# Dense matmuls of a two-layer decoder step: 1,152 moving columns in three matmuls, low weights in two

### What is the reference?

```python
def mlp(h, w_up, w_down):
    return jnp.square(jax.nn.relu(h @ w_up)) @ w_down      # 1024 -> 4096 -> 1024

for layer in range(DEPTH):                                  # DEPTH = 2
    hp, hs = rmsnorm(xp, norm_mix_g[layer]), rmsnorm(xs, norm_mix_g[layer])
    # even: pooling | differential attention (paged past K/V); odd: short convolution | dilated windows
    yp, ... = mixer(hp, w_in, w_out, ...)                   # proj = h @ w_in; ...; y = concat @ w_out
    ys, ... = mixer(hs, w_in, w_out, ..., past)
    xp, xs = xp + yp, xs + ys
    xp = xp + mlp(rmsnorm(xp, norm_mlp_g[layer]), w_up[layer], w_down[layer])
    xs = xs + mlp(rmsnorm(xs, norm_mlp_g[layer]), w_up[layer], w_down[layer])
```

### Which lines change?

The high and the low activations of an operand lie in one tensor, `a_two` and `b_two`. A step now has 5 matmuls: the high weights go over columns 0 to 383 of the high part, over columns 384 to 575 of both parts (192 and 192 in one matmul), and over columns 0 to 383 of the low part; the low weights go over columns 0 to 383 and, in a matmul of 192 columns, over columns 384 to 575 of the high part. The low activations' last 192 columns so end in PSUM columns of their own (`acc_y`). VectorE copies them to SBUF and adds them to `acc_x`, with a wait behind each of the two, before the tile is taken out as before.

```diff
-        acc_h = halves[0:2]
+        CUT = 384
+        ACC0 = 512 - CUT
+        acc_n = [t[:, ACC0:ACC0 + N] for t in acc]
+        acc_x = [t[:, 512:512 + N - CUT] for t in acc]
+        acc_y = [t[:, 512 + N - CUT:512 + 2 * (N - CUT)] for t in acc]
...
+        a2, b2 = (t[:, :].rearrange("p (m k n) -> p m k n", m=2, n=N) for t in (a_two, b_two))
...
+        lo_part = at("lo_part", W_S + 6656, N - CUT)
...
-            def dense(group, n_groups, m_hi, m_lo, ready, ready_base, hook=None, peel=False):
+            def dense(group, n_groups, m, ready, ready_base, hook=None, peel=False):
...
-                            for n, (w, m) in enumerate(((whi_v, m_hi), (whi_v, m_lo), (wlo_v, m_hi))):
-                                for h in range(2):
-                                    last = pe.matmul(acc_h[s][:, h, :], w[s][:, k, :], m[:, k, NH * h:NH * h + NH],
-                                                     start=(k == 0 and n == 0), stop=(k == KT_N - 1 and n == 2))
+                            wh, wl = whi_v[s][:, k, :], wlo_v[s][:, k, :]
+                            left, right = acc[s][:, ACC0:512], acc[s][:, 512:512 + 2 * (N - CUT)]
+                            pe.matmul(left, wh, m[:, 0, k, 0:CUT], start=(k == 0), stop=False)
+                            pe.matmul(right, wh, m[:, :, k, CUT:N], start=(k == 0), stop=False)
+                            pe.matmul(left, wh, m[:, 1, k, 0:CUT], start=False, stop=False)
+                            pe.matmul(left, wl, m[:, 0, k, 0:CUT], start=False, stop=(k == KT_N - 1))
+                            last = pe.matmul(acc_x[s], wl, m[:, 0, k, CUT:N], start=False, stop=(k == KT_N - 1))
...
+            def whole(G, q):
+                dve.tensor_copy(lo_part[:, :], acc_y[q % 2]).then_inc(lo_copied, 1)
+                dve.wait_ge(lo_copied, G * 4 + (q + 1))
+                dve.tensor_tensor(acc_x[q % 2], acc_x[q % 2], lo_part[:, :], ALU.add).then_inc(acc_sum, 1)
+                dve.wait_ge(acc_sum, G * 4 + (q + 1))
...
                     for q in range(4):
                         dve.wait_ge(tile_done, G * 4 + (q + 1))
+                        whole(G, q)
...
-                    dve.tensor_tensor(dst, acc_h[q % 2], r_h, ALU.mult).then_inc(acc_free, 1)
+                    dve.tensor_tensor(dst, acc_n[q % 2], rnorm[:, :], ALU.mult).then_inc(acc_free, 1)
...
-                    dve.tensor_tensor(dp[:, :, 0:L0], rl(a0), rl(rnorm[:, 0:NH]), ALU.mult)
-                    dve.tensor_tensor(dp[:, :, L0:32], rl(a1[:, 0:SEQ - NH]), rl(rnorm[:, NH:SEQ]), ALU.mult)
-                    dve.tensor_tensor(dst[:, SEQ:N], a1[:, SEQ - NH:NH], rnorm[:, SEQ:N], ALU.mult).then_inc(acc_free, 1)
+                    a_ = acc_n[q % 2]
+                    dve.tensor_tensor(dp, rl(a_[:, 0:SEQ]), rl(rnorm[:, 0:SEQ]), ALU.mult)
+                    dve.tensor_tensor(dst[:, SEQ:N], a_[:, SEQ:N], rnorm[:, SEQ:N], ALU.mult).then_inc(acc_free, 1)
```

More of the change, by code:

```diff
@@ L170, in build @@
         x = at("x", W_X, KT_N * N)
-        a_hi, a_lo = at("a_hi", W_A, KT_N * N, F32R), at("a_lo", W_A + KT_N * N, KT_N * N, F32R)
-        b_hi, b_lo = at("b_hi", W_B, KT_N * N, F32R), at("b_lo", W_B + KT_N * N, KT_N * N, F32R)
+        a_two, b_two = (at(n, w, 2 * KT_N * N, F32R) for n, w in (("a_two", W_A), ("b_two", W_B)))
         xk = tiles(x, 8)
-        ahk, alk, bhk, blk = (tiles(t, 8) for t in (a_hi, a_lo, b_hi, b_lo))
+        ahk, alk, bhk, blk = (tiles(t, 8, first) for t in (a_two, b_two) for first in (0, KT_N))
+        a2, b2 = (t[:, :].rearrange("p (m k n) -> p m k n", m=2, n=N) for t in (a_two, b_two))
         raw = [at(f"raw{i}", W_RAW + 2048 * i, 2048) for i in range(2)]
@@ L314, in build @@
         q_zero, rtok_ready = sem("q_zero"), sem("rtok_ready")
+        lo_copied, acc_sum = sem("lo_copied"), sem("acc_sum")
         def tok_cols(v, g, c):
@@ L625, in mlp @@
                 G0, fa, fb = t0 // 4, 8 * (1 + 2 * L), (8, 48)[L]
-                dense(lambda i: i + G0, 2, ahk, alk, a_ready, fa, hook=mean_square(1 + 2 * L), peel=True)
-                dense(lambda i: i + (G0 + 2), 2, bhk, blk, b_ready, fb)
+                dense(lambda i: i + G0, 2, a2, a_ready, fa, hook=mean_square(1 + 2 * L), peel=True)
+                dense(lambda i: i + (G0 + 2), 2, b2, b_ready, fb)
                 with pe.Fori(1, 4) as c:
-                    dense(lambda i: c * 4 + (i + G0), 2, ahk, alk, a_ready, fa)
-                    dense(lambda i: c * 4 + (i + (G0 + 2)), 2, bhk, blk, b_ready, c * 8 + fb)
+                    dense(lambda i: c * 4 + (i + G0), 2, a2, a_ready, fa)
+                    dense(lambda i: c * 4 + (i + (G0 + 2)), 2, b2, b_ready, c * 8 + fb)
             def token_major(T, kb, g):
@@ L754, in _ @@
             pe.wait_ge(x_ready, 8)
-            dense(lambda i: i, 1, ahk, alk, a_ready, 0, hook=mean_square(0), peel=True)
+            dense(lambda i: i, 1, a2, a_ready, 0, hook=mean_square(0), peel=True)
             pe.wait_ge(s_hist, 32)
@@ L762, in _ @@
             rows_of(0)
-            dense(lambda i: i + 1, 3, ahk, alk, a_ready, 0)
+            dense(lambda i: i + 1, 3, a2, a_ready, 0)
             pe.wait_ge(acc_free, 2 + T_AB + 16)
@@ L843, in _ @@
             pe.wait_ge(SS[0]["fin_d"], 1)
-            dense(lambda i: i + T_OA // 4, 2, bhk, blk, b_ready, 0)
+            dense(lambda i: i + T_OA // 4, 2, b2, b_ready, 0)
             mlp(0, T_M0)
-            dense(lambda i: i + T_CD // 4, 3, ahk, alk, a_ready, 16, hook=mean_square(2), peel=True)
+            dense(lambda i: i + T_CD // 4, 3, a2, a_ready, 16, hook=mean_square(2), peel=True)
             pe.wait_ge(acc_free, 2 + T_CD + 12)
@@ L884, in _ @@
             for g in range(3):
-                dense(lambda i: i + (T_CD // 4 + 3 + 3 * g), 3, ahk, alk, a_ready, 16,
+                dense(lambda i: i + (T_CD // 4 + 3 + 3 * g), 3, a2, a_ready, 16,
                       hook=conv_rows if g == 0 else None, peel=(g == 0))
@@ L967, in _ @@
             pe.wait_ge(SS[1]["fin_d"], 1)
-            dense(lambda i: i + T_OC // 4, 2, bhk, blk, b_ready, 40)
+            dense(lambda i: i + T_OC // 4, 2, b2, b_ready, 40)
             mlp(1, T_M1)
@@ L1040, in evac @@
                 def evac(G, i, q):
-                    dst = proj[:, ds(i * (4 * N) + (4 * group0 + q) * N, N)].rearrange("p (h c) -> p h c", h=2)
-                    dve.tensor_tensor(dst, acc_h[q % 2], r_h, ALU.mult).then_inc(acc_free, 1)
+                    dst = proj[:, ds(i * (4 * N) + (4 * group0 + q) * N, N)]
+                    dve.tensor_tensor(dst, acc_n[q % 2], rnorm[:, :], ALU.mult).then_inc(acc_free, 1)
                 return evac
             def to_proj_streams(group0=0):
-                L0 = NH // 16
                 def evac(G, i, q):
@@ L1052, in evac @@
                     rl = lambda v: v.rearrange("p (l r) -> p r l", r=16)
-                    a0, a1 = acc_h[q % 2][:, 0, :], acc_h[q % 2][:, 1, :]
-                    dve.tensor_tensor(dp[:, :, 0:L0], rl(a0), rl(rnorm[:, 0:NH]), ALU.mult)
-                    dve.tensor_tensor(dp[:, :, L0:32], rl(a1[:, 0:SEQ - NH]), rl(rnorm[:, NH:SEQ]), ALU.mult)
-                    dve.tensor_tensor(dst[:, SEQ:N], a1[:, SEQ - NH:NH], rnorm[:, SEQ:N], ALU.mult).then_inc(acc_free, 1)
+                    a_ = acc_n[q % 2]
+                    dve.tensor_tensor(dp, rl(a_[:, 0:SEQ]), rl(rnorm[:, 0:SEQ]), ALU.mult)
+                    dve.tensor_tensor(dst[:, SEQ:N], a_[:, SEQ:N], rnorm[:, SEQ:N], ALU.mult).then_inc(acc_free, 1)
                 return evac
@@ L1062, in up @@
                 z = zbuf[:, N * j:N * j + N]
-                dve.tensor_tensor(z.rearrange("p (h c) -> p h c", h=2), acc_h[j], r_h, ALU.mult).then_inc(acc_free, 1)
+                dve.tensor_tensor(z, acc_n[j], rnorm[:, :], ALU.mult).then_inc(acc_free, 1)
                 dve.wait_ge(acc_free, G * 4 + (q + 3))
@@ L1071, in post @@
                     at_ = ds(i * (4 * N) + q * N, N)
-                    dve.tensor_tensor(b_lo[:, at_], sqbuf[:, N * (q % 2):N * (q % 2) + N], b_hi[:, at_].bitcast(F32),
-                                      ALU.subtract).then_inc(b_ready, 1)
+                    low = ds(i * (4 * N) + (KT_N + q) * N, N)
+                    dve.tensor_tensor(b_two[:, low], sqbuf[:, N * (q % 2):N * (q % 2) + N],
+                                      b_two[:, at_].bitcast(F32), ALU.subtract).then_inc(b_ready, 1)
                 return post
             def down(G, i, q):
-                xt = x[:, ds(i * (4 * N) + q * N, N)].rearrange("p (h c) -> p h c", h=2)
-                dve.tensor_tensor(xt, xt, acc_h[q % 2], ALU.add).then_inc(acc_free, 1)
+                xt = x[:, ds(i * (4 * N) + q * N, N)]
+                dve.tensor_tensor(xt, xt, acc_n[q % 2], ALU.add).then_inc(acc_free, 1)
             def fin_post(f, gcol):
@@ L1540, in post @@
                     act.wait_ge(sq_up, s0 + i * 4 + (q + 1))
-                    act.activation(b_hi[:, ds(i * (4 * N) + q * N, N)], sqbuf[:, N * (q % 2):N * (q % 2) + N],
```

(1 more changed line is left out.)

### What does the profiler show before the change?

The page is one execution under the profiler, slowest core; times in us unless marked ns, Lnnn a source line. Parts: engine busy times, 40 slices in busy tenths (PEclk is TensorE's granted clock), DMA queues, the critical chain, the costliest instruction groups (busy, mean ns, idle before and its releaser), DMA issues.

```text
span 2002.2 us, 38534 instructions
## 1 busy us (share of the span) xinstructions
PE 1861.8 (93%) x15285; PEld 1708.6 (85%) x15285; DVE 944.6 (47%) x1468; ACT 601.4 (30%) x1149; POOL 210.3 (11%) x310
## 2 busy tenths in 40 slices
PE   5998898899999999999889999599888999999998
PEld 4985566699999999999888989467547999999998
DVE  5335676445353434444453343266754543434354
ACT  3114555332121212321134141156422322212122
POOL 3612333020000000200000000000001100000002
PEclk9998999799999999999989989899978999999999
DMA  5238999227767767322120221289942477532221
GB/s 184 85 95 291 320 331 308 99 67 248 250 231 251 251 230 247 122 73 84 64 80 22 84 69 63 81 305 310 305 143 87 151 245 245 211 136 79 76 83 68
DMA packets 174337, 333.91 MB, mean 167 GB/s; under 512 B 9130, under 2 KB 116324, under 8 KB 172877
## 3 DMA queue, kind: packets, MB, share of 16 engines
q1 hardware_dynamic: 161749, 211.46, 31.9%
q0 software_dynamic: 12480, 120.97, 17.0%
HBM read 321.97 MB, written 97.83 MB: 210 GB/s over the span
## 4 chain that ended last, share of the span: by engine, by line
PE 81%; DVE 7%; DMA 5%; ACT 3%; issue 2%; SPq 1%; POOLq 0%; POOL 0%; DVEq 0%; ACTq 0%
PE pp L598 64%; PE pp L666 4%; PE pp L710 2%; PE pp L681 2%; PE pp L864 2%; DMA vring<-in_cache_b_kv 2%; PE pp L880 1%; DMA out_new_d_prompt<-k_tok 1%; PE pp L693 1%; PE pp L871 1%; PE pp L949 1%; DVE rnorm L1036 1%; DMA vring_l<-in_cache_b_kv 1%; DMA x_tok<-in_x_sample 1%; DVE wlo L1008 1%
## 5 line engine op out<-in xcount | busy, mean ns | idle before, releaser
L1512 ACT ACTIVATE whi<-raw 128x1024 fp32r<-128x1024 f32 x208 | 220.5, 1061 | 991.6 <-PE pp L598 981.6
L598 PE MATMUL pp<-a_hi,whi 128*128 128x288 f32 x2048 | 442.5, 298 | 17.8 <-DVE wlo L1008 13.1
L598 PE MATMUL pp<-a_lo,whi 128*128 128x288 f32 x2048 | 440.5, 297 | 0.0
L598 PE MATMUL pp<-a_hi,wlo 128*128 128x288 f32 x2048 | 440.3, 297 | 0.0
L598 PEld LDWEIGHTS pp<-a_hi,whi 128*128 128x128 f32 x2048 | 332.1, 190 | 20.0 <-DVE wlo L1008 14.3
L598 PEld LDWEIGHTS pp<-a_hi,wlo 128*128 128x128 f32 x2048 | 332.0, 190 | 0.0
L598 PEld LDWEIGHTS pp<-a_lo,whi 128*128 128x128 f32 x2048 | 331.9, 190 | 0.0
L598 PE MATMUL pp<-b_hi,whi 128*128 128x288 f32 x1280 | 275.4, 297 | 5.3 <-DVE wlo L1008 4.0
L1008 DVE TENSOR_TENSOR wlo<-raw,whi 128x1024 fp32r<-128x1024 f32 x208 | 257.6, 1239 | 38.0 <-ACT whi L1512 38.0
L598 PE MATMUL pp<-b_lo,whi 128*128 128x288 f32 x1280 | 274.9, 296 | 0.0
L598 PE MATMUL pp<-b_hi,wlo 128*128 128x288 f32 x1280 | 274.4, 296 | 0.0
(11 more groups left out here) (220 smaller groups left out, 1772.6 us busy)
## 6 DMA issues: line engine op xcount, KB each, us to landing
out_new_d_sample<-in_cache_d_kv POOLq DMA_DIRECT2D x32, 2040.0 KB, 8.2
raw<-in_w_up SPq DMA_DIRECT2D x32, 1024.0 KB, 5.4
raw<-in_w_down SPq DMA_DIRECT2D x32, 1024.0 KB, 5.1
raw<-in_w_in_cd SPq DMA_DIRECT2D x24, 1024.0 KB, 5.2
kring<-in_cache_d_kv SPq DMA_DIRECT2D x48, 512.0 KB, 5.6
vring<-in_cache_d_kv SPq DMA_DIRECT2D x48, 512.0 KB, 5.7
kring_l<-in_cache_b_kv SPq DMA_DIRECT2D x64, 256.0 KB, 4.3
vring_l<-in_cache_b_kv POOLq DMA_DIRECT2D x64, 256.0 KB, 4.8
```

Of the source, the lines that this page charges most:

```text
L598: last = pe.matmul(acc_h[s][:, h, :], w[s][:, k, :], m[:, k, NH * h:NH * h + NH], start=(k == 0 and n == 0), stop=(k == KT_N - 1 and n == 2))
L1512: act.activation(whi_v[j], raw_v[q // 2][:, :, j, :], ACT.Copy).then_inc(whi_ready, 1)
```

### How long did it take before?

| | before |
|---|---|
| time, median of 3 runs | 2001.15 us (1993.63 to 2003.03) |
| span of the profiled execution | 2002.2 us |
| mean granted TensorE clock | 0.961 |
| TensorE matmul busy | 1861.8 us, 93% of the span |
| weight loads busy (beside the matmuls) | 1708.6 us, 85% |
| VectorE busy | 944.6 us, 47% |
| ScalarE busy | 601.4 us, 30% |
| dense matmuls (line 598) on the chain that ended last | 64% |

### What did the forecast say?

The prediction took TensorE to bound the dense stages and summed 2001 us, +6 us for weight loads not hidden under the short matmul and +7 us for VectorE's work at stage ends to about 2014 us, range 1975 to 2415.

### Did it help?

The edit cost 0.92% of the run time.

The changed kernel takes 2022.27 us (median of 4 runs, 2014.48 to 2025.44) against 2002.09 us before: ratio 1.0092, interval 1.0055 to 1.0129. It is slower by 0.9%, by that ratio about 18 us. The profiled execution's span is 2012.9 us, at a time of 2014.48 us and a granted clock of 0.961 as before.

The account below looks back on a forecast made before the run.

Parts of the forecast that it names:

- A load of 110 ns: TensorE dense step: a weight load of 110 ns outlasts the 94 ns short matmul; step 805 ns, +6 us.
- Six matmuls of before take 802 ns: TensorE dense stages before the change: 133.7 ns per matmul of 288 columns, six per step, 1,664 steps.
- its fixed part, 13.7 ns: TensorE dense matmul: 133.7 ns less 120 ns streaming 288 columns; all that removing one matmul per step can save.
- the predicted 789 ns: TensorE step after the change with loads hidden: four matmuls of 174 ns, one of 94; 13 ns less, 22 us.
- VectorE's merge costs 0.7 us at about ten stage ends, 7 us: VectorE copy and addition, 0.34 us each per tile: hidden within a stage, shown at stage ends, +7 us.
- The heavier rival: TensorE short matmul at plain float32's four-pass pace: about 348 ns, step 1,042 ns, kernel about 2,400 us; chance 0.3.
- The way to not slower: TensorE dense steps: loads hide and the fixed part is saved whole, 2001 - 22 + 7 = 1986 us.

### Why was the prediction right, and which of its terms was off?

The main cause of the loss is the matmul of 192 columns. A weight load of 128 by 128 float32r needs 108.3 ns, and under 192 columns there are only 87.5 ns; the matmul behind waits for its weights, and takes 196.7 ns to the next start where others of its size take about 174. These 22 ns a step, an estimated 37 us over the 1,664 steps, are more than the removed matmul saves, so the step went from 799.4 to 805.7 ns. The merge on VectorE is the smaller cause: by the waits of TensorE at the stage ends, 5.5 us. That the floor belongs to the short matmul's slot was shown by changing only where the columns are cut (with it go the widths of the merge and of the matmul over both parts). With the cut at 448 the short one has 128 columns and its slot stays at 108.3 ns, the kernel is 2.4% slower than before; with the cut at 320 the shortest has 256 columns, the wait is gone, and the kernel is 0.4% faster than before. That it is the load and not some other least spacing of matmuls rests on the records: the loads start 108.3 ns apart, while the short matmul itself gives way after 87.5 ns with 192 columns and after 57.5 ns with 128. A lighter load was not tried.

- *A load of 110 ns would no longer hide under a matmul of 192 columns, and the step would be 805 ns.* Right: the step is 805.7 ns. The Trainium skill ("TensorE: Matmul & The Clock Gate", section "LDWEIGHTS (loading the stationary operand)") puts a load at the number of its columns over 1.2, in ns, whatever the rows, which gives an estimate of 106.7 ns for 128; the traces agree for these loads, with 108.3 ns.
- *Six matmuls of before take 802 ns.* The stretch of the first MLP shows 799.4. The change in the step is therefore 6.3 ns and 10.5 us, where the prediction had 6 us; by its own 805 less 802 ns it would have been 5 us.
- *The removed matmul saves its fixed part, 13.7 ns, the rest of 133.7 ns over one column per cycle.* This is the term that the runs don't bear out. From one start to the next, the matmuls that no load held up took 57.5 ns at 128 columns and 230.8 at 512, which is 0.451 ns a column, more than the 0.417 of one column per cycle at the granted full clock (2.4 GHz), and leaves next to nothing fixed. What a matmul fewer saves then hangs on the sizes. With the cut at 320, where no load holds a matmul up, it was 6.8 ns a step. With the cut at 384 the matmuls of a step hold the engine, by the spacing of their loads, for 108.3 ns (the short one) and four times for 173 to 176; with 87.5 ns for the short one they would sum to 786 ns, an estimate, 14 under before. With the loads hidden the step would so have come close to the predicted 789 ns, but not for the reason given. The six matmuls of before were dear: in the stretch of the first MLP 675 of 2,700, every fourth, were followed by the next start only after 140 ns, the others after 130 to 132. Why is open.
- *VectorE's merge costs 0.7 us at about ten stage ends, 7 us.* Nearly right by the waits: 0.8 us at seven of them, 5.5 us; the times alone don't settle it. Within a stage it costs nothing, since the step without the merge was 806.1 ns.
- *The heavier rival, a fall back to the pace of plain float32, 348 ns for 192 columns, chance 0.3, about 2,400 us.* It did not occur, nor with 128 columns. It was also priced from the wrong row: the 16 transposes of 128 columns at 241 ns each (first line below, from the trace of before: PE busy, granted clock, DMA share, GB/s) ran at a granted clock of 0.53. At 1.0 the same transposes start 109 ns apart, and the plain float32 matmuls of 288 columns at 40 us (second line, clock 1.00) 242 ns apart, 0.84 ns a column. By that, 192 columns would take 161 ns and the kernel about 2,090 us, an estimate; the upper end of the range, 2415 us, rested on the slow row.

```profile
1302.50:1306.40 3.90, 3.85 (x16) 0.53 0.36 92
```

```profile
40.15 1.13 PE L619 MATMUL pp<-sqsum,con 128*128 128x288 f32 x4
```

- *The way to not slower, a saving of 22 us with all loads hidden.* It needs matmuls that hide the loads. With the cut at 320 and without the merge it came to 0.65%, 13 us, since that cut saved 6.8 ns a step and not 13.

The sum, 10.5 us for the steps and 5.5 us for the stage ends, is 16 us; 18 us were measured (11 to 26), and 13 were forecast. The mechanism was right, and its load of 110 ns was read off the trace of before. That the total came so near is in part luck: the steps were put 4.5 us too low and the merge 1.5 us too high.

### What carries over to other kernels?

Here a float32r matmul that brings its own weights held the engine at least as long as the load of the next ones, 108.3 ns. So work out the load's time from the spacing of loads of the same type after a wait, and cut the columns so that no matmul falls below it. Before a row is used as a price, look at the clock that was granted in it. Here an uneven cut of the same 1,728 columns into the same five matmuls moved the kernel from 0.4% faster (shortest 256) to 0.9% (192) and 2.4% slower (128). When a short matmul is suspected, read the one behind it: the lost time is recorded there.

### What did the runs show of the hardware that was not expected?

The matmul's cost per column was not 1 / 2.4 GHz = 0.417 ns but about 0.45 ns, at a granted clock of 1.0: float32r matmuls started 113 to 118 ns apart at 256 columns, 133.3 in the mean at 288, 147 to 149 at 320, 173 to 175 at 384, 202 to 204 at 448 and 231 at 512. The Trainium skill's page "TensorE: Matmul & The Clock Gate", section "Back-to-back issue gap", gives N / 2.4 + 2.5 ns as the gap of an isolated matmul at full clock, an estimate of 215.8 ns for 512, and a measured 131 ns at 512 for a stream of loads and matmuls; the traces differ from both with 231 ns, and the measurement decides.

The 108.3 ns are those of float32r loads. Ahead of the float32 transposes of line 666 in the trace of before, with as many rows and columns, the second load after a wait starts 56 to 66 ns after the first; why they differ is open.
